# A hybrid decoder step on one core: wider raw weight slots, two convolution buffers, another order of sums, small loads on another queue

### What is the reference?

```python
z = rmsnorm(x, lp['g_pre_mix']) @ lp['w_in']
u, va, q, k, vb = jnp.split(z, ...)
a_out = chunk_gmlp(gelu(u), rmsnorm(gelu(va)), lp['w_s'], lp['b_s'])
o = attend(q, k, vb, lam)
b_out = rmsnorm(o, lp['g_subln']) * (1.0 - lam_init)
mix = jnp.concatenate([a_out, b_out], axis=-1) @ lp['w_out']
h = x + rmsnorm(mix, lp['g_post_mix'])
up = rmsnorm(h, lp['g_pre_ffn']) @ lp['w_up']
c, new_hist = causal_dwconv(conv_hist, up, lp['w_conv'], lp['b_conv'])
gate, val = jnp.split(c, 2, axis=-1)
y = (jax.nn.gelu(gate) * val) @ lp['w_down']
out = h + rmsnorm(y, lp['g_post_ffn'])
```

### What does the change do?

It has five parts.

1. In the output projection two more raw slots (`wmore`) come into use from unit 86 on (U_WIDE), so a unit's slot is u % 4, and a load waits for the low part of the unit before it in its slot. The load of unit 85 goes ahead of the wait for `m_lo`. The four parts of `xres` are issued behind the loads of units 90, 94, 98 and 102. The stores of h are issued one unit later, and the first two units of pair 0 wait for two units less.
2. In attention the four `head_loads(j + 1)` are issued by ACT behind the exp of the sample scores of batch j, the four `token_loads(j + 1)` (`ws`, `wb`, `V`, `vnew`) by ACT between the root `osq` and the gelu of u, and the `bsb` load by ACT behind `p_exp(0)`. For batch 0 SP issues them, ahead of pages 8 to 11. `bsb` has a semaphore of its own. ACT's last batch is written out behind its loop.
3. The convolution's inputs have two pairs of buffers, `ubs[n % 2]`, and the waits for their reuse refer to pair n - 2.
4. For pair 1 `unit_lo(1, O_S2)` comes before `fill_sum(O_A22)`, and `sums_mid(1)` is cut into `sums_u` and `sum_c22`, which stand behind `sum_s4(1)` instead of behind the convolution of pair 0.
5. POOL makes the low parts of the first two down-projection units before it copies the history of pair 43 out.

```diff
+U_WIDE = U_OUT + 6
...
+    wmore = sb("wmore", [P, 2, UNIT], at=d)
...
-    ub = [sb(f"ub{i}", [P, UB], at=f) for i in range(2)]
+    ubs = [[sb(f"ub{i}", [P, UB], at=f) for i in range(2)]]
...
+    ubs.append([sb(f"ub{2 + i}", [P, UB], at=f) for i in range(2)])
...
+    def out_slot(u):
+        return u % 4 if u >= U_WIDE else u % RAW
...
+    def out_before(u):
+        return max((x for x in range(u) if out_slot(x) == out_slot(u)), default=-1)
...
+    def head_loads(eng, q, j):
+        wait_past(eng, s["pscore_ready"], 4 * j)
+        q.dma_start(qT[:], zq_d[bass.ds(j, 1), :, 0:SEQ].rearrange("a p n -> (a p) n")).then_inc(hq_landed, 16)
...
+    def token_loads(eng, q, j):
+        wait_past(eng, s["gm_ready"], j)
+        q.dma_start(ws[:], wsT[bass.ds(j, 1)].rearrange("a p n -> (a p) n")).then_inc(g_landed, 16)
+        q.dma_start(wb[:], wblk[bass.ds(j, 1)].rearrange("a p n -> (a p) n")).then_inc(g_landed, 16)
+        wait_past(eng, s["pv_ready"], j)
+        q.dma_start(V[:], v_out[bass.ds(j, 1)].rearrange("a b p n -> p (a b) n")).then_inc(hv_landed, 16)
+        wait_past(eng, s["spv_ready"], j)
+        q.dma_start(vnew[:], vs_out[bass.ds(DT * j, DT)].rearrange("t h n -> t (h n)")).then_inc(sv_landed, 16)
+    def bias_load(eng, q, j):
+        wait_past(eng, s["ao_sample"], j)
+        q.dma_start(bsb[:], bs[bass.ds(j, 1), :].to_broadcast([P, P])).then_inc(b_landed, 16)
...
         sp.wait_ge(v_stored[1], 16 * H)
+        token_loads(sp, sy, 0)
+        bias_load(sp, sy, 0)
...
             w_load(U_HEADS, 0, 4, j)
-            sp.dma_start(ws[:], wsT[bass.ds(j, 1)].rearrange("a p n -> (a p) n")).then_inc(g_landed, 16)
...
             if not last:
-                head_loads(j + 1)
                 for n in range(8):
                     page(n, j + 1)
...
+        def out_load(u):
+            wait_past(sp, w_lo, out_before(u) + 1)
+            row = u if u < U_FFN else u - 2 * KD
+            sp.dma_start(out_raw(u), wstream[row * P:(row + 1) * P, :]).then_inc(out_landed(u)[0], 16)
+
+        for u in range(U_OUT + 5, U_END):
+            if u == U_WIDE:
+                sp.wait_ge(m_lo, KD)
+                sp.wait_ge(s["spv_ready"], DB)
+            out_load(u)
+            if u - U_OUT in (10, 14, 18, 22):
+                q = (u - U_OUT - 10) // 4
+                sp.dma_start(xres[:, 4 * q:4 * q + 4, :], xT[:, 4 * q:4 * q + 4, :]).then_inc(r_landed[q], 16)
+            if u - U_FFN in (15, 18, 21, 24):
+                h_store(0, (u - U_FFN - 15) // 3)
...
                 p_exp(g_)
+                if g_ == 0 and not first:
+                    bias_load(act, sc, j)
...
                 s_exp(g_)
+            if not last:
+                head_loads(act, sc, j + 1)
             w_split_hi(U_HEADS, 1, 4, j)
...
             sc.activation(osq[:], pb[:, 4, 0:NS], ACT.Sqrt, scale=1.0 / HD, bias=EPS).then_inc(s["ssd_done"], 1)
+            if not last:
+                token_loads(act, sc, j + 1)
             act.wait_ge(s["u_evac"], j + 1)
             sc.activation(ug[:], ug[:], ACT.Gelu_apprx_tanh).then_inc(s["ugelu"], 1)
...
-                act.wait_ge(cv_done, 2 * n)
-                act.wait_ge(hist_cp, 2 * n)
+                wait_past(act, cv_done, 2 * n - 2)
+                wait_past(act, hist_cp, 2 * n - 2)
...
-        for n in range(KF):
+        for n in range(KF - 1):
             hist(n, 1)
             hist(n, 0)
             hist_new(n, 1)
             hist_new(n, 0)
-        for q in range(88):
+        hist(KF - 1, 1)
+        hist(KF - 1, 0)
+        for q in range(len(DN_ORDER)):
+            if q == 2:
+                hist_new(KF - 1, 1)
+                hist_new(KF - 1, 0)
...
         sum_s2(1)
+        unit_lo(1, O_S2)
         forms(fill_sum, O_A22)
-        unit_lo(1, O_S2)
         forms(fill_lo, O_S2)
         unit_lo(1, O_A22)
         forms(fill_lo, O_A22)
         sum_s4(1)
-        for t in range(2):
-            v.memset(ub[t][:, 0:2], 0.0).then_inc(ub_zero, 1)
+        sums_u(1)
+        for t in range(4):
+            v.memset(ubs[t // 2][t % 2][:, 0:2], 0.0).then_inc(ub_zero, 1)
+        sum_c22(1)
         unit_lo(1, O_S4)
         first_out(1)
         first_c21()
         first_out(0)
         conv(0, 1)
         conv(0, 0)
-        sums_mid(1)
         gate(0)
```

More of the change, by code:

```diff
@@ L317, in sem @@
         return nc.alloc_semaphore(name)
-    w_landed = [sem(f"w_landed{i}") for i in range(RAW)]
+    w_landed = [sem(f"w_landed{i}") for i in range(RAW + 2)]
     w_hi, w_lo, w_used = sem("w_hi"), sem("w_lo"), sem("w_used")
@@ L424, in tile_out, with out_raw, out_landed @@
         return pb[:, bank:bank + 2, 0:TH]
+    def out_slot(u):
+        return u % 4 if u >= U_WIDE else u % RAW
+    def out_raw(u):
+        q = out_slot(u)
+        return wraw[:, q, :] if q < RAW else wmore[:, q - RAW, :]
+    def out_landed(u):
+        return w_landed[out_slot(u)], 16 * len([x for x in range(u + 1) if out_slot(x) == out_slot(u)])
+    def out_before(u):
+        return max((x for x in range(u) if out_slot(x) == out_slot(u)), default=-1)
     def out_at(t, m):
@@ L774, in _, with batch @@
                 w_split_hi(U_V, c, 4, i)
-        def batch(j):
+        def batch(j, first=False, last=False):
             wait_past(act, s["spv_ready"], j)
@@ L838, in batch @@
             sc.activation(osq[:], pb[:, 4, 0:NS], ACT.Sqrt, scale=1.0 / HD, bias=EPS).then_inc(s["ssd_done"], 1)
+            if not last:
+                token_loads(act, sc, j + 1)
             act.wait_ge(s["u_evac"], j + 1)
             sc.activation(ug[:], ug[:], ACT.Gelu_apprx_tanh).then_inc(s["ugelu"], 1)
-        batch(0)
-        with act.Fori(1, DB) as j:
+        batch(0, first=True)
+        with act.Fori(1, DB - 1) as j:
             batch(j)
+        batch(DB - 1, last=True)
         act.wait_ge(w_used, U_OUT)
@@ L987, in conv_tap2 @@
             f_ = n + KF * t
-            sc.activation(cv[t][:, 0:NC_], ub[t][:, 2:UB], ACT.Identity,
+            sc.activation(cv[t][:, 0:NC_], ubs[n % 2][t][:, 2:UB], ACT.Identity,
                           scale=cs[:, C_W + 4 * KF + f_:C_W + 4 * KF + f_ + 1],
@@ L1610, in first_out @@
             out = pb[:, 1 + t, 0:TH]
-            v.tensor_copy(ub[t][:, 2 + TH:2 + SEQ], out[:, 0:SEQ - TH])
-            v.tensor_copy(smp_new(ub[t]), by_seq(out[:, SEQ - TH:TH])).then_inc(c22_done if t else c12_done, 1)
+            v.tensor_copy(ubs[0][t][:, 2 + TH:2 + SEQ], out[:, 0:SEQ - TH])
+            v.tensor_copy(smp_new(ubs[0][t]), by_seq(out[:, SEQ - TH:TH])).then_inc(c22_done if t else c12_done, 1)
         def first_c21():
             dve.wait_ge(u_half, 2)
-            v.tensor_copy(ub[1][:, 2:2 + TH], pb[:, 3, 0:TH]).then_inc(c21_done, 1)
+            v.tensor_copy(ubs[0][1][:, 2:2 + TH], pb[:, 3, 0:TH]).then_inc(c21_done, 1)
         def gate(n):
```

101 lines of the change are left out of this document (43 added, 58 removed).

### What does the profiler show before the change?

One profiled execution on the slowest core, in us unless ns is written; L12 is line 12 of the kernel. 1 busy time (PEld: TensorE's weight loads), 2 busy tenths in 40 slices (PEclk: granted clock), 3 DMA queues, 4 the chain that ended last, 5 costly groups with the idle time before them and its releaser, 6 DMA issues.

```text
span 2697.8 us, 49476 instructions
## 1 busy us (share of the span) xinstructions
PE 2550.9 (95%) x19608; PEld 2430.2 (90%) x19608; DVE 1418.3 (53%) x2017; ACT 978.1 (36%) x1412; POOL 661.4 (25%) x515
## 2 busy tenths in 40 slices
PE   7999999999997999699999999999999999999995
PEld 7999966677777889699999999999999999999994
DVE  5000144454443367888888888888888202130115
ACT  5111133344334344444444444444444222221221
POOL 3333321112214600011111111111111433333331
PEclk9999999999998999899999999999999999999997
DMA  4333599999995455133333333333333442424221
GB/s 175 108 101 122 162 328 348 357 352 341 346 343 197 147 162 173 56 117 110 110 109 109 109 108 112 108 108 108 108 108 129 149 134 86 150 86 151 85 79 71
DMA packets 140277, 428.81 MB, mean 159 GB/s; under 512 B 16784, under 2 KB 35216, under 8 KB 138448
## 3 DMA queue, kind: packets, MB, share of 16 engines
q1 hardware_dynamic: 138544, 421.76, 46.4%
q0 software_dynamic: 1568, 4.72, 0.4%
HBM read 389.83 MB, written 36.33 MB: 158 GB/s over the span
## 4 chain that ended last, share of the span: by engine, by line
PE 79%; DMA 7%; DVE 5%; issue 3%; SPq 3%; POOL 2%; ACT 2%; ACTq 0%; DVEq 0%; POOLq 0%
PE pb L2069 11%; PE pb L2071 11%; PE pb L2070 11%; PE pb L2095 7%; PE pb L2098 7%; PE pb L2097 7%; PE pb L409 5%; PE pb L411 5%; PE pb L410 5%; DMA wraw<-in_wstream 3%; PE pb L1865 2%; DMA pg<-in_kpages 2%; POOL wl L1141 1%; PE pb L1801 1%; SPq L525 1%
## 5 line engine op out<-in xcount | busy, mean ns | idle before, releaser
L2069 PE MATMUL pb<-reg,uh 128*128 128x288 f32 x2408 | 713.9, 296 | 21.6 <-DVE u L1590 12.2
L2071 PE MATMUL pb<-reg,ul 128*128 128x288 f32 x2408 | 712.6, 296 | 0.0
L2070 PE MATMUL pb<-reg,uh 128*128 128x288 f32 x2408 | 708.9, 294 | 0.0
L962 ACT ACTIVATE uh<-ua 128x1024 fp32r<-128x1024 f32 x301 | 318.0, 1057 | 442.7 <-PE pb L2071 206.2
L2069 PEld LDWEIGHTS pb<-reg,uh 128*128 128x128 f32 x2408 | 453.6, 188 | 22.9 <-issue 20.7
L2070 PEld LDWEIGHTS pb<-reg,uh 128*128 128x128 f32 x2408 | 456.3, 189 | 0.0
L2071 PEld LDWEIGHTS pb<-reg,ul 128*128 128x128 f32 x2408 | 454.5, 189 | 0.0
L1541 DVE TENSOR_TENSOR ul<-ua,uh 128x1024 fp32r<-128x1024 f32 x301 | 367.1, 1220 | 114.1 <-ACT uh L962 114.1
L409 PE MATMUL pb<-xh,wh 128*128 128x288 f32 x1280 | 387.1, 302 | 19.3 <-DVE xl L1195 18.2
L410 PE MATMUL pb<-xl,wh 128*128 128x288 f32 x1280 | 379.2, 296 | 0.0
L411 PE MATMUL pb<-xh,wl 128*128 128x288 f32 x1280 | 378.1, 295 | 0.0
(11 more groups left out here) (248 smaller groups left out, 4344.7 us busy)
## 6 DMA issues: line engine op xcount, KB each, us to landing
ua<-in_wstream SPq DMA_DIRECT2D x260, 512.0 KB, 3.7
wraw<-in_wstream SPq DMA_DIRECT2D x144, 512.0 KB, 3.7
pg<-in_kpages SPq DMA_DIRECT2D x128, 512.0 KB, 5.5
pg<-in_vpages SPq DMA_DIRECT2D x128, 512.0 KB, 5.6
g_d<-gv SPq DMA_DIRECT2D x44, 288.0 KB, 2.1
xh<-g_d SPq DMA_DIRECT2D x8, 1152.0 KB, 9.8
xres<-in_xT SPq DMA_DIRECT2D x4, 1152.0 KB, 9.1
h_d<-mix SPq DMA_DIRECT2D x8, 576.0 KB, 4.5
```

Of the source, the lines that this page charges most:

```text
L962: sc.activation(uh[q % SLOTS][:], ua[src][:], ACT.Copy).then_inc(u_hi, 1)
L2069: te.matmul(out, whk, xhk, start=opens and k == 0, stop=False, skip_group_check=again)
L2070: te.matmul(out, whk, xlk, start=False, stop=False, skip_group_check=again)
L2071: m = te.matmul(out, wlk, xhk, start=False, stop=k == HK - 1, skip_group_check=again)
```

### How fast was the old version?

| what | us |
|---|---|
| median of 3 runs | 2702.85 |
| lowest, highest | 2700.05, 2703.58 |
| the profiled execution, device time | 2699.59 |
| its span in the trace | 2697.8 |
| time outside the span | 1.8 |

### What happened to the run time?

New time over old: 0.9829, so faster.

The changed kernel takes **2655.96 us** (median of 4 runs, 2655.26 to 2657.97) where the kernel before takes 2703.22 (4 runs, 2700.05 to 2705.25): ratio **0.9829**, 95% interval 0.9817 to 0.9841, 47 us less. The prediction was 2653, from 2633 to 2677. The profiled execution took 2656.24 us, its span is 2654.6.

A forecast was written before the change was run, and what follows sets the result against it. PE, busy 95% of the span, was taken to lose time in four places; -34 - 13 + 1 - 2 = -48 us from 2699.6 gives 2651.6, or 2654.9 from the median 2702.85; forecast 2653, range 2633 to 2677.

The forecast's parts named there:

- Output projection, -34: Output projection: four raw slots make PE the bound; 34 us saved, at most 35.5, below 24.
- rival of a second ring: Output projection: a second ring (POOL, or loads slowed by xres) holds, half the gain, 2670 us; chance 0.07.
- Attention, -13: Attention: small loads moved to ACT save 13 us net (-24.3 + 9 + 2.5), ends -22 and 0.
- Page waits with their clock, -24.3: Attention: PE's waits for K pages after the first batch go, 21.3 us, plus 3 us of half clock.
- The new wait on ACT, +9: Attention, second score product: four loads ahead of gelu cost PE some 1.3 us a batch, 9 us over seven.
- Batch 0, +2.5: Attention, batch 0: five loads now ahead of pages 8 to 11 make PE wait 1 to 3 us longer.
- the DMA engines are the bound: Attention rival: page waits only change their name, attention gains nothing, sum -35, 2666 us; chance 0.18.
- First sums, +1: Start of up-projection: the wait moves from A22 to the next A11, stretch 1 us longer, from -6 to +3.
- Convolution buffers, 0: Up-projection: two convolution input buffers relax waits of ACT, DVE and POOL that PE's work covers; nothing gained.
- POOL's order, -2: End of up-projection: PE begins down-projection up to 3.9 us earlier, 2 us remain, from 0 to -4.
- The rival that ACT stands until its loads land: Attention, four loads before gelu: ACT waits for landing, 7 x 6.6 = +46 us, 2712 in all; chance 0.03.
- the one that issue is free: Attention rival: ACT's issue costs nothing, attention gains 22 us, sum -57, 2644 us; chance 0.14.

The follow-up runs named there:

- E2: Changed kernel with three raw slots in the output projection instead of four: 2653.86 us, ratio 0.9821.
- E3: Changed kernel with all four xres loads in front of the first load into the new slots: 2661.35 us, ratio 0.9847.
- E12: Changed kernel with the edits of E4 and E8, E10's place for the token loads, and batch 0's five small loads behind page 15: 2642.31 us.
- E7: Changed kernel with ACT issuing the four token loads behind the gelu of u instead of ahead of it: 2660.27 us, ratio 0.9839.
- E9: Changed kernel with the edits of E7 and E8 together: 2662.06 us, ratio 0.9849.
- E10: Changed kernel with ACT issuing the four token loads in the batch itself, behind the second p_exp: 2660.64 us, ratio 0.9851.
- E1: Kernel before the change with part 1 alone (four raw slots, spread xres loads): 2665.75 us, ratio 0.9865.
- E8: Changed kernel with the heads' first weight unit (512 KB) sent behind K page 15, not between pages 11 and 12: 2650.95 us, ratio 0.9809.
- E11: E7 with K pages 8 to 15 loaded for only 64 of their 128 partitions: 2658.93 us, ratio 0.9842.
- E5: Changed kernel with DVE's order of before in pair 1: 2652.93 us, ratio 0.9815.
- E4: Changed kernel with SP sending g_store(0) behind pair 2's loads of A11, A22 and A12: 2649.94 us, ratio 0.9806.
- E6: Changed kernel with POOL copying the last pair's history ahead of its first two down-projection rests, as before: 2657.40 us, ratio 0.9838.

### Why was the prediction right, and where a step failed?

**Output projection, -34: right, -35.3.** The step "PE becomes the bound" is seen in 96.00 busy of 96.00 us. From unit 82 to the first pairs it takes 201.3 us, 202 were announced. The late unit or two that I allowed for did not come. E2 confirms the round divided by the slots, E3 that xres's place was part of it (6.6 us or more). The rival of a second ring is refuted.

**Attention, -13: right in sign and inside its ends, but mis-sized: -7.2 in the profiled pair, -8.7 by the medians.** The prediction said itself that a stretch above 470 us would speak against it; it is 470.8. Taken apart:

- *Page waits with their clock, -24.3: wrong, -13.3.* Of the 21.3 us that were to go in batches 1 to 7, 7.3 stayed. The failed step is "some 5.2 MB ... take 15 us and end near 476, while PE wants them at 477.4. So both waits go". In the same batch of the changed kernel page 8 leaves 2.1 us behind the first K pages (2.3 in my sum), but page 15 lands 19.6 us behind them (17.6 in my sum), and PE is ready at 18.9. The rate was not the mistake, the bytes were: from page 8's issue to page 15's landing 6.25 MB pass at 358 GB/s. I had left out POOL's two stores of 0.56 MB, which fall among pages 8 to 11, and some 0.6 MB of the first V pages, which SP issues before page 15 has landed. The 3 us that I took for the clock were not there: 0.99 granted in both traces.
- *The new wait on ACT, +9: right in place, +6.0.* The table load starts 1.46 us late (1.5 in my sum), PE waits 0.4 to 1.05 us per batch (1.3).
- *Batch 0, +2.5: +1.7 here, more elsewhere.* It takes 60.2 us instead of 58.5, but 61.7 to 62.8 in seven other traces with the same loads; E12 gets it back.

-13.3 + 6.0 is the measured -7.2; batch 0's waits are inside the first number.

What the term did not see is that its two halves are not independent. From page 8's issue to page 15's landing the engines have room at first and then none. What they moved in all, and the two parts of that stretch:

```profile
DMA packets 2423, 6.25 MB, mean 358 GB/s; under 512 B 303, under 2 KB 995, under 8 KB 2423
```

```profile
462.86:468.00 5.14, 5.14 (x44) 3.67 (x42) 2.19 (x5) 3.74 (x4) 2.40 (x3) 1.00 0.77 241
468.00:480.33 12.33, 10.56 (x77) 7.52 (x73) 7.09 (x20) 4.30 (x15) 0.00 (x0) 1.00 1.02 406
```

So page 12 leaves 3.2 us earlier than before behind the first K pages (8.3 instead of 11.4), but page 15 lands only 1.3 us earlier (19.6 instead of 20.9): from issue to landing pages 12 to 15 now take longer. The four pages before the change, and then with it (count, KB, median us to landing):

```profile
pg<-in_kpages SPq DMA_DIRECT2D x4, 512.0 KB, 5.6
```

```profile
pg<-in_kpages SPq DMA_DIRECT2D x4, 512.0 KB, 7.5
```

The engines' share is 0.94 over the stage before and after, and E7, E9 and E10 show that a delay of ACT taken away comes back as a wait for pages. So the rival "the DMA engines are the bound" (0.18) was nearer to the truth than the chance it got, though attention did gain. The Trainium skill, "DMA: Bandwidth & Descriptors", section "Issuing engines are not separate DMA queues", was the rule behind it: a second issuer saves only the time of issuing, usually small beside the transfer. This case agrees more than the 8.7 us suggest: in E7 and E10 ACT issues the same four loads and SP is spared the same time, and by their medians against E1's some 4 us are left. So where the loads' bytes stand, ahead of page 8 in the change, counts, by these medians, about as much as the issue time, and E8 got most of its 4.6 us from the order of the bytes. That fewer bytes would free PE is argued from these runs, not shown: E11 failed to take load off the engines.

**First sums, +1: right, +1.0, step by step.** DVE idles 1.12 us before S2's rest (1.1), PE resumes A22 6.4 us earlier (6.3), and the wait moves to pair 2's A11, whose load stands behind g_store(0): 6.9 us for "about 8". E5 and E4 show the two halves of that reading, the wait that moves and the store that holds it.

**Convolution buffers, 0: right.** From pair 3 to pair 43's S4 it takes 912.77 us in both traces.

**POOL's order, -2: right, -2.0.** The first down matmul comes 5.5 us behind the start of S4 instead of 9.15; 2.0 remain. E6 gives 1.5 of it to the order and the other half microsecond to where the half clock fell.

**Sum.** -48 forecast, -43.4 between the two profiled executions (2699.59 and 2656.24), -47.3 between the medians. That the median came within 3 us is partly luck: between the profiled executions the sum is 4.6 us too large (attention gave 5.8 less than forecast, the output projection 1.3 more), and the one before lay 3.6 us under its median (with 478.0 us of attention where E1's took 482.5), the one after at its median. The rival that ACT stands until its loads land (0.03) is refuted by the 1.46 us; the one that issue is free (0.14) is nearly true where the engine has work queued ahead, as in E7 (0.33 us), and there it bought nothing.

### What carries over to other kernels?

Count a ring's round and divide by its slots; the smallest number that comes under the consumer's time was enough here (three), and one more bought nothing. When a wait disappears, look for what is queued next on the issuing engine: here a store in front of a load kept 5 of 6 us. In a stage where the DMA engines are nearly always busy (0.94 here), do not sum the waits: ask what stands ahead of the wanted bytes, all engines' stores included, and move whole transfers behind them.

### What did the runs show that I had not expected?

A page of 256 KB written to 64 partitions moves at 209 GB/s with the engines fully busy, one of 512 KB to 128 at 418: in E11's two rows a packet of 4 KB takes 325 ns to the 64 partitions and 162 ns to the 128 (medians). The Trainium skill, "DMA: Bandwidth & Descriptors", section "The descriptor swizzle", says of a transfer to 128 partitions that partitions 0 to 63 are written through the even ports and 64 to 127 through the odd ones. E11's two rows agree with half of the ports at half of the rate; that the ports are the reason is not shown.

A DMA issued by ACT cost its engine little where instructions already waited in it (E7: the table load right behind the root, the loads beside it, 0.33 us idle behind them), and 1.46 us for four where the next instruction stood behind them.
